# The first half of layer 0's memory keys, made in the opening instead of the routing stage

## The chip, the cores and the metric

The kernel runs on one core of a Trainium2 chip. It is one launch. The metric is the device time of that core in microseconds (us), as the median of several executions. One further execution is profiled, and all durations below come from it.

## The reference, cut to what matters

Two blocks run one after the other. The first has two layers: attention and local mixers, then a mixture of 32 experts. The second has two layers too: a hybrid mixer, then attention to 256 memory tokens. The keys and values of that last attention depend on no earlier result:

```python
mem_n = rms_norm(mem, norm_mem_w[l])                       # 256 x 1024
k = (mem_n @ wk.astype(h.dtype)).reshape(b, m, MEM_HEADS, MEM_HEAD_DIM)
v = (mem_n @ wv.astype(h.dtype)).reshape(b, m, MEM_HEADS, MEM_HEAD_DIM)
```

So the kernel may make the keys of layer l of the second block at any time before they are read. It makes them inside layer l of the first block, stores them in device memory (`kv_scratch`) and reads them back much later.

## The kernel before, in words

Everything is float32. Each engine has its own instruction list, written out in one order by hand, and semaphores tie the lists together. Large weights come as tiles of 2 MB (128 partitions x 8 chunks x 512 columns). SyncE (SP) issues them in a fixed order into `ring`, which has four slots (helper `dense`, line 1337). The load of tile g waits until TensorE (PE) has released tile g - 4.

Layer 0 of the first block goes through these stages:

- **Opening.** Four modulation tiles are multiplied with the conditioning vector (`ada`, line 617: 64 instructions of 128 columns each). VectorE (DVE) adds the bias (`add_bias`), PE turns the result to columns (`turn_mod_columns`), DVE makes scale and shift (`mod_columns`, semaphore `modc_ready`), and ScalarE (ACT) applies them to the turned stream x (`turned_stream`, line 1689) so that the products with the input weights can begin (`of_rows`, line 552).
- **Input products.** Keys and values, queries and gates for four groups of 128 tokens. ACT norms the 256 memory rows here (lines 1713 to 1719) and PE turns them between its products: one turn of the norm weights (line 686) and four of memory (`turn_memory`, through `turn`, line 540). DVE multiplies each with the norm weights of both layers (`take_memory`), and ACT writes the result to `memT_scratch`.
- **Attention** with the other modulation tiles and products as filling.
- **Output and routing.** `mixed` multiplies with the output weights, `route` (line 812) makes the logits of 128 tokens. DVE picks experts and plans the blocks of tokens. PE has short products for this plan (lines 834 to 838 and 847), and between them it makes the memory keys: `memory_keys(n)` (line 805) issues n products of 128 x 256, two instructions each. All 64 of them, 128 instructions, are made in this stage, from two ring tiles (`MEM_K`), with 8, 2, 15, 14 and 25 products at its five places. ACT copies each half bank of keys out (`keys_out`, line 1747) and writes them to `kv_scratch` (`keys_to_memory`).
- **Experts.** PE turns the gathered blocks of tokens (`turn_block`, line 867) and then runs 32 experts of three tiles each (`products`, lines 901 to 907); `up(0, 0, 0)` is the first tile. A few tiles go to borrowed places instead of the ring (`ASIDE`). DVE makes the table of output rows meanwhile, and PE has thin products for that too (`output_table`, lines 881 to 885), which also need the second turned block on DVE's way.

Ring tiles of layer 0 in order: 4 modulation tiles (0 to 3), the input tiles (4, 5, 6 and 9), 8 more modulation tiles, 4 of layer 1, 2 of output weights (20, 21), 2 of memory keys (22, 23), then the expert tiles.

The memory rows are loaded with one transfer of 1 MB after ring tile 5, and six small transfers of weight rows follow on the same queue.

## Time and profile before

| what | value |
| --- | --- |
| time, median of 3 runs | 2271.34 us (2271.28 to 2274.32) |
| profiled execution: its time | 2273.04 us |
| profiled execution: span of the core | 2271.2 us |
| PE busy | 2028.6 us (89% of the span) |
| DVE, ACT, POOL busy | 787.0, 457.1, 187.6 us |
| bytes moved | 649.57 MB, mean 286 GB/s |

The span is from the first to the last instruction on the core. A busy engine is not yet the engine that decides: PE can be busy in a stage because it is the bound there or because it has filling work while another engine is. The chain of waits tells which it is.

### The profile page before, as it was taken

What the parts mean: (1) busy time and instruction counts of PE and PEld (TensorE: products, weight loads), DVE (VectorE), ACT (ScalarE), POOL (GpSimd) and SP (SyncE); (2) the same over time, 40 slices, a digit from 0 to 9 for tenths busy, and PEclk for the clock granted to TensorE, in tenths of its full rate; (3) what the DMA queues carried; (4) which work ended last, traced back from release to release, by engine and by line L of the source; (5) the groups of instructions that cost most, each with busy time, mean ns of one, the idle gap of its engine ahead of it and who ended that gap; (6) DMA issues with size and microseconds to landing.
All of it is one profiled execution on the core that took longest, in us unless ns stands there. A gap on an engine that the chain in (4) does not pass through costs nothing.

```text
span 2271.2 us, 30298 instructions
## 1 busy us (share of the span) xinstructions
PE 2028.6 (89%) x11971; PEld 1212.6 (53%) x11972; DVE 787.0 (35%) x1835; ACT 457.1 (20%) x1059; POOL 187.6 (8%) x236
## 2 busy tenths in 40 slices
PE   6999999989977779989987777789999999999998
PEld 4566566444433335757443333345775575775574
DVE  1355574111111126657111111115466322366413
ACT  2142102111111112411211111111223122123212
POOL 2000001111111110000111111110000000000000
PEclk9999999999999999999999999999999999999999
DMA  9235669999999996499999999999342343343230
GB/s 382 112 131 225 277 234 365 423 424 425 426 426 426 425 377 255 194 394 364 422 397 424 424 426 425 426 380 360 112 168 112 112 149 116 144 168 147 90 134 19
DMA packets 66723, 649.57 MB, mean 286 GB/s; under 512 B 16252, under 2 KB 16804, under 8 KB 26672
## 3 DMA queue, kind: packets, MB, share of 16 engines
q1 hardware_dynamic: 44992, 597.89, 64.1%
q0 software_dynamic: 19408, 40.55, 4.9%
q10 hardware_dynamic: 2208, 9.52, 1.0%
q8 instruction: 82, 1.34, 0.2%
q14 instruction: 33, 0.27, 0.0%
HBM read 627.81 MB, written 47.32 MB: 297 GB/s over the span
## 4 chain that ended last, share of the span: by engine, by line
PE 64%; DMA 30%; DVE 3%; ACT 2%; issue 1%; SPq 0%; POOL 0%; DVEq 0%; POOLq 0%
DMA ring<-in_moe 24%; PE ps L901 12%; PE ps L1096 10%; PE ps L552 8%; PE ps L1110 6%; PE ps L1207 5%; PE ps L540 3%; DMA ring<-in_denseA 3%; PE ps L729 3%; PE ps L1279 3%; PE ps L907 3%; PE ps L574 2%; PE ps L805 2%; PE ps L1075 1%; PE ps L617 1%; PE ps L601 1%
## 5 line engine op out<-in xcount | busy, mean ns | idle before, releaser
L901 PE MATMUL ps<-ring,scr 128*64 128x256 f32 (+1 forms) x4624 | 637.8, 427 | 156.5 <-DMA ring<-in_moe 152.0
L901 PEld LDWEIGHTS ps<-ring,scr 128*64 128x64 f32 x4624 | 319.4, 137 | 447.6 <-DMA ring<-in_moe 210.4
L1981 DVE TENSOR_TENSOR scr<-ps,scr 128x512 f32<-128x512 f32 (+3 forms) x98 | 54.7, 558 | 550.9 <-PE ps L901 464.0
L1096 PE MATMUL ps<-ring,hT 128*128 128x512 f32 (+1 forms) x576 | 242.8, 573 | 0.0
L552 PE MATMUL ps<-ring,hT 128*128 128x512 f32 (+1 forms) x512 | 197.3, 543 | 0.5 <-ACT hT L1649 0.5
L1580 POOL DMA_INDIRECT ys_scratch<-scr,ytab x128 | 125.1, 977 | 802.3 <-DVE scr L2647 768.6
L1818 ACT ACTIVATE scr<-ps 128x512 f32<-128x512 f32 x64 | 38.2, 597 | 731.1 <-PE ps L901 666.5
L2647 DVE COPY scr<-ps 128x1024 f32<-128x1024 f32 x64 | 78.4, 1225 | 262.2 <-PE ps L901 236.6
L1096 PEld LDWEIGHTS ps<-ring,hT 128*128 128x128 f32 x576 | 106.6, 190 | 111.5 <-issue 108.6
L1649 ACT ACTIVATE scr<-ps 128x256 f32<-128x256 f32 (+2 forms) x168 | 71.3, 436 | 398.0 <-PE ps L540 398.0
L1110 PE MATMUL ps<-hT,ring 128*128 128x256 f32 x640 | 147.2, 385 | 0.0
L552 PEld LDWEIGHTS ps<-ring,hT 128*128 128x128 f32 x512 | 96.5, 191 | 91.7 <-issue 88.0
L1110 PEld LDWEIGHTS ps<-hT,ring 128*128 128x128 f32 x640 | 119.9, 192 | 18.0 <-issue 0.7
L1662 ACT ACTIVATE scr<-scr,small 128x256 f32<-128x256 f32 (+2 forms) x128 | 67.6, 528 | 51.2 <-DVE small L1985 40.9
L574 PEld LDWEIGHTS ps<-scr 128*128 128x128 f32 x512 | 65.2, 192 | 16.7 <-issue 15.6
L540 PE MATMUL ps<-cst,scr 128*128 128x128 f32 x332 | 61.0, 280 | 13.9 <-ACT scr L1662 11.5
L617 PE MATMUL ps<-ring,small 128*32 128x128 f32 x1536 | 55.1, 304 | 20.4 <-DMA ring<-in_denseA 20.4
L574 PE MATMUL ps<-scr 128*128 128x64 f32 x512 | 64.9, 272 | 3.2 <-DVE hb L1981 3.2
L729 PE MATMUL ps<-hT,ring 128*128 128x512 f32 (+1 forms) x192 | 65.8, 491 | 0.0
L1075 PE MATMUL ps<-ring,hb 128*128 128x512 f32 x128 | 58.0, 609 | 7.5 <-DMA ring<-in_denseB 7.5
L617 PEld LDWEIGHTS ps<-ring,small 128*32 128x32 f32 x1536 | 47.5, 123 | 29.3 <-issue 14.5
L1981 DVE TENSOR_TENSOR scr<-ps,cst 128x256 f32<-128x256 f32 (+2 forms) x96 | 32.8, 341 | 83.4 <-PE ps L601 72.2
(352 smaller groups left out, 2062.8 us busy)
## 6 DMA issues: line engine op xcount, KB each, us to landing
ring<-in_moe SPq DMA_DIRECT2D x183, 2048.0 KB, 16.1
ring<-in_denseB SPq DMA_DIRECT2D x46, 2048.0 KB, 7.9
ring<-in_denseA SPq DMA_DIRECT2D x36, 2048.0 KB, 16.9
modB<-mod_scratch POOLq DMA_DIRECT2D x10, 512.0 KB, 11.9
ring<-in_moe SPq DMA_DIRECT2D x5, 1024.0 KB, 14.7
S<-in_moe SPq DMA_DIRECT2D x4, 1024.0 KB, 11.2
scr<-ys_scratch SPq DMA_DIRECT2D x4, 1024.0 KB, 7.3
ring<-in_denseB SPq DMA_DIRECT2D x4, 1024.0 KB, 11.4
```

The costliest lines, as they stand in the source:

```text
L540: last = nc.tensor.transpose(bank[:, i * P:(i + 1) * P], c, ident)
L552: last = mm(bank[:, 0:cols], lhs(c), w(c), start=(c == 0), stop=(c == n - 1))
L574: last = mm(T["bank"][:, o:o + hw], sbuf_pT[:, i % 2, k, :], values(n, h, k), start=(k == 0), stop=(k == nkc(n) - 1))
L617: last = mm(bank[32 * q:32 * q + 32, 0:P], cact32[:, c, :], w[:, c, q * P:(q + 1) * P], start=(c == 0), stop=(c == DC - 1))
L729: last = mm(T["open"][:, 0:tok], w[:, c, off:off + P], hT8[:, c, 0:tok], start=(c == 0), stop=(c == DC - 1))
L901: last = mm(out, lhs(c)[:, 0:64], w(c)[:, half * q:half * (q + 1)], start=(c == 0), stop=(c == n - 1))
L1075: last = mm(bank, memV[:, c, (k % 2) * P:(k % 2 + 1) * P], w[:, c, :], start=(c == 0), stop=(c == DC - 1))
L1096: last = mm(T["open"][:, 0:cols], hT16[:, c, t * P:(t + 1) * P], w[:, c, 0:cols], start=(c == 0), stop=(c == DC - 1))
L1110: last = mm(T["open"][:, q * 256:(q + 1) * 256], w[:, c, m * P:(m + 1) * P], hT16[:, c, :], start=(c == 0), stop=(c == DC - 1))
L1207: last = mm(bank, lhs(c), w[:, c, :], start=(c == 0), stop=(c == DC - 1))
L1580: pool.indirect_dma_start(halves, bass.IndirectOffsetOnAxis(ap=ytab[:, h, b:b + 1], axis=0), y[:, h * 512:(h + 1) * 512], None, bounds_che ...
L1981: return V.tensor_tensor(out, a, b, op)
```

## The change

Half of layer 0's memory keys (one tile of key weights, 32 products) moves from the routing stage to the opening, and with it everything the keys need: the load of the memory rows, the norm, the turns and the multiplication with the norm weights. The key tile goes to `hT`, which is free then, and no longer through the ring, so every later ring tile has a number lower by one. In the routing stage 32 products stay, 8, 2, 12, 10 and 0 at the five places. The diff, cut to its core:

```diff
@@ names, order of the ring
+    opening_keys = hb[:, 0, :]
+    memory_of = [modB[:, 2 * k:2 * k + 2, :].rearrange("p a (c t) -> p (a c) t", c=4) for k in range(DEPTH)]
...
-    SEG_A = (4 + 4 + 8 + 4 + 2 + 2, 4 + 8 + 2 + 2)
+    SEG_A = (4 + 4 + 8 + 4 + 2 + 1, 4 + 8 + 2 + 2)
@@ PE, opening
+            def opening_product(m):
+
+                bank = sc_bank()
+                for q in range(2):
+                    for c in range(DC):
+                        last = mm(bank[:, q * 256:(q + 1) * 256], hT8[:, c, (2 * m + q) * P:(2 * m + q + 1) * P],
+                                  memory_of[0][:, c, :], start=(c == 0), stop=(c == DC - 1))
+                last.then_inc(sc_full, 1)
+
             if l == 0:
+                pe.wait_ge(ident_in, 16)
+                pe.wait_ge(opening_rows, 16 * 6)
+                nc.tensor.transpose(tp_bank()[:, 0:80], nmem_rows, ident[0:80, 0:80]).then_inc(tp_full, 1)
+                pe.wait_ge(mem_norm, 1)
+                for i in range(4):
+                    turn_memory(i)
+                pe.wait_ge(tp_free, T["tp"])
+                pe.wait_ge(opening_key, 16)
+                opening_product(0)
                 pe.wait_ge(c_ready, 1)
                 for j in range(4):
                     ada(g + j)
-                pe.wait_ge(ident_in, 16)
+                    if j == 1:
+                        opening_product(1)
                 turn_mod_columns()
@@ PE, queries and gates: the five turns go
-                    if t == 0:
-                        pe.wait_ge(mem_norm, 1)
-                        nc.tensor.transpose(tp_bank()[:, 0:80], nmem_rows,
-                                            ident[0:80, 0:80]).then_inc(tp_full, 1)
-                    else:
-                        turn_memory(t - 1)
...
-                    if t == 0:
-                        turn_memory(3)
-                    else:
+                    if t > 0:
                         turn_qk(t - 1)
@@ PE, routing
-            mk_at = g + 2
+            mk_at = g + 2 - (l == 0)
...
-            T["keys"] = 0
+            T["keys"] = 4 * DC if l == 0 else 0
...
-            memory_keys(3 * nt + 3 if l == 0 else 12)
+            memory_keys(12)
...
-            memory_keys(3 * nt + 2 if l == 0 else 12)
+            memory_keys(10 if l == 0 else 12)
@@ SP
-                     + [d["denseB"][l][j] for j in MEM_K])
+                     + [d["denseB"][l][j] for j in MEM_K[1 - l:]])
             if l == 0:
+                sp_.dma_start(lnB[:, :, :], d["mem_2"].rearrange("(t p) n -> p t n", p=P)).then_inc(mem_rows, 16)
+                sp_.dma_start(ident, d["consts"][:, 0:P]).then_inc(ident_in, 16)
+                sp_.dma_start(hT[:, :], d["denseB"][l][MEM_K[0]]).then_inc(opening_key, 16)
                 dense(lambda i: tiles[i], 4, baseA[l])
-                sp_.dma_start(ident, d["consts"][:, 0:P]).then_inc(ident_in, 16)
...
-                sp_.dma_start(lnB[:, :, :], d["mem_2"].rearrange("(t p) n -> p t n", p=P)).then_inc(mem_rows, 16)
@@ ACT, opening (the six loads of weight rows go from SP to ACT, ahead of the first activation)
+                act.dma_start(nmem_rows[0:16, :], d["norm_mem_w_2"].rearrange("l (c p) -> (l c) p", p=P)
+                              ).then_inc(opening_rows, 16)
...
                 act.wait_ge(c_in, 16)
                 A(ce, cact[:, :, :], ACT.Exp, scale=-1.0).then_inc(c_exp, 1)
-                T["tp"] += 1
-            act.wait_ge(modc_ready, l + 1)
...
+                act.wait_ge(mem_rows, 16)
                 for t in range(NX):
                     last = A(modB[:, t, :], lnB[:, t, :], ACT.Square, accum_out=rstd[:, t:t + 1])
...
+                for k in range(2):
+                    act.wait_ge(sc_full, T["sc"] + 1)
+                    A(opening_keys[:, k * 512:(k + 1) * 512], scb(T["sc"]), ACT.Copy).then_inc(sc_free, 1)
+                    T["sc"] += 1
+                act.wait_ge(sc_free, T["sc"])
+                act.dma_start(kv_d[l][:, 0:D], opening_keys).then_inc(key_half_out, 16)
...
-            keys_out(0)
-            keys_out(1)
-            keys_to_memory(0)
+            if l > 0:
+                keys_out(0)
+                keys_out(1)
+                keys_to_memory(0)
@@ DVE: take_memory and the copies of the weight columns go ahead of add_bias
+                dve.wait_ge(key_half_out, 16)
...
-            T["sc"] += 8
-            T["sc_free"] += 8
+            T["sc"] += 6 if l == 0 else 8
+            T["sc_free"] += 6 if l == 0 else 8
```

## Rows read from the trace of the kernel before

**Rows 1.** The page, part 4: the chain that ended last, by engine.

```profile
PE 64%; DMA 30%; DVE 3%; ACT 2%; issue 1%; SPq 0%; POOL 0%; DVEq 0%; POOLq 0%
```

**Rows 2.** Windows, opening: us, busy us (x) of PE, PEld, DVE, ACT, POOL, clock, DMA share, GB/s.

```profile
0.00:8.00 8.00, 0.00 (x0) 0.01 (x1) 2.29 (x6) 1.52 (x3) 5.90 (x14) 1.00 0.73 261
...
22.00:24.00 2.00, 2.00 (x40) 1.65 (x32) 0.00 (x0) 0.00 (x0) 0.00 (x0) 0.50 0.91 374
```

**Rows 3.** Timeline, 0 to 45 us: start us, busy us, engine, line, what, [idle before].

```profile
1.20 2.03 SPq L1337 DMA_DIRECT2D ring<-in_denseA  x4
...
9.45 3.64 PE L617 MATMUL ps<-ring,small 128*32 128x128 f32 x64 [9.45 <-DMA ring<-in_denseA]
...
25.92 3.24 PE L617 MATMUL ps<-ring,small 128*32 128x128 f32 x64 [1.81 <-DMA ring<-in_denseA]
...
31.27 5.70 ACT L1689 ACTIVATE hT<-ps,small 128x128 f32<-128x128 f32 x16 [28.70 <-DVE small L2184]
...
34.72 7.03 PE L552 MATMUL ps<-ring,hT 128*128 128x512 f32 x16
```

**Rows 4.** Timeline, 52 to 67 us, ACT: the memory rows are normed.

```profile
52.73 1.09 ACT L1713 ACTIVATE modB<-lnB 128x1024 f32<-128x1024 f32 x1
...
54.96 1.28 ACT L1715 ACT_TABLE_LOAD   x1
...
66.22 2.19 ACT L1719 ACTIVATE lnB<-lnB,small 128x1024 f32<-128x1024 f32 x2 [0.23 <-DVE small L2225]
```

**Rows 5.** Timeline, DVE: one turned group of memory is taken.

```profile
80.81 1.29 DVE L1981 TENSOR_TENSOR modB<-ps,small 128x512 f32<-128x512 f32 x2
```

**Rows 6.** The chain in order of time, 70 to 79 us: start us, us, what.

```profile
70.97 0.07 PE ps L686
...
77.95 0.44 PE ps L540 x4
```

**Rows 7.** Timeline, 180 to 294 us, PE: an ada tile, and products after thin work.

```profile
183.30 1.96 PE L617 MATMUL ps<-ring,small 128*32 128x128 f32 x64
...
277.37 15.68 PE L552 MATMUL ps<-ring,hT 128*128 128x512 f32 x32
```

**Rows 8.** Timeline, 321 to 376 us, PE: the end of the routing stage.

```profile
321.35 6.72 PE L805 MATMUL ps<-scr,ring 128*128 128x256 f32 x30
...
337.39 1.95 PE L847 MATMUL ps<-scr 128*128 128x8 f32 x16 [1.93 <-DVE scr L1981]
339.19 12.72 PE L805 MATMUL ps<-scr,ring 128*128 128x256 f32 x50
...
355.11 3.67 PE L901 MATMUL ps<-ring,scr 128*64 128x256 f32 x32 [1.24 <-DVE scr L2651]
...
366.46 3.17 PE L885 MATMUL ps<-scr 128*128 128x40 f32 x14
369.56 5.53 PE L901 MATMUL ps<-ring,scr 128*64 128x256 f32 x32
```

**Rows 9.** Timeline, 335 to 366 us, DVE.

```profile
352.19 0.59 DVE L2626 MEMSET scr<- 128x640 f32 x1 [2.79 <-PE ps L805]
...
353.98 0.69 DVE L2651 COPY scr<-ps 128x512 f32<-128x512 f32 x1 [0.60 <-PE ps L867]
...
360.26 0.69 DVE L2634 COPY scr<-ps 128x512 f32<-128x512 f32 x1 [1.61 <-PE ps L867]
```

**Rows 10.** Timeline, 325 to 380 us, SP: issues of transfers.

```profile
340.48 0.33 SPq L1370 DMA_DIRECT2D cst<-in_moe  x1
351.95 0.33 SPq L1337 DMA_DIRECT2D ring<-in_moe  x1
...
375.13 4.20 SPq L1337 DMA_DIRECT2D ring<-in_moe  x2
```

**Rows 11.** Windows of the routing stage's end, columns as in rows 2.

```profile
373.00:375.00 2.00, 2.00 (x18) 1.08 (x14) 0.00 (x0) 0.00 (x0) 0.00 (x0) 0.91 0.04 16
...
384.00:388.00 4.00, 4.00 (x38) 2.56 (x36) 1.44 (x2) 0.66 (x2) 1.96 (x2) 1.00 0.98 418
```

More of the change, by code:

```diff
@@ L625, in turn_mod_columns, with turn_memory @@
                 turn([mst[:, j, :] for j in range(4)])
-            if l == 0:
+            def turn_memory(i):
+                t, c = i // 2, 4 * (i % 2)
+                turn([lnB[:, t, (c + j) * P:(c + j + 1) * P] for j in range(4)])
+            def opening_product(m):
[5 more added lines that the diff above has]
+                last.then_inc(sc_full, 1)
+            if l == 0:
+                pe.wait_ge(ident_in, 16)
[7 more added lines that the diff above has]
+                opening_product(0)
                 pe.wait_ge(c_ready, 1)
@@ L656, in gates_in @@
                 of_rows(gc_at, t, 0, 256)
-            def turn_memory(i):
-                t, c = i // 2, 4 * (i % 2)
-                turn([lnB[:, t, (c + j) * P:(c + j + 1) * P] for j in range(4)])
             def turn_qk(t):
@@ L1700, in _ @@
             if l == 0:
+                act.dma_start(nmem_rows[0:16, :], d["norm_mem_w_2"].rearrange("l (c p) -> (l c) p", p=P)
+                              ).then_inc(opening_rows, 16)
+                for k, n in enumerate(("norm_mix_w_2", "norm_xq_w_2", "ssm_norm_w_2")):
+                    act.dma_start(nmem_rows[32 + 16 * k:48 + 16 * k, :], d[n].rearrange("l (c p) -> (l c) p", p=P)
+                                  ).then_inc(opening_rows, 16)
+                for k, n in enumerate(("ln2_g", "ln2_b")):
+                    act.dma_start(nmem_rows[16 + 8 * k:24 + 8 * k, :], d[n][0].rearrange("(c p) -> c p", p=P)
+                                  ).then_inc(opening_rows, 16)
                 act.wait_ge(c_in, 16)
                 A(ce, cact[:, :, :], ACT.Exp, scale=-1.0).then_inc(c_exp, 1)
-                T["tp"] += 1
-            act.wait_ge(modc_ready, l + 1)
-            for t in range(l, 4):
-                turned_stream(l, t)
-                if t == 1 and l > 0:
-                    root_of_row(3)
-            if l == 0:
-                act.wait_ge(mem_rows, 16 * 7)
+                act.wait_ge(mem_rows, 16)
                 for t in range(NX):
@@ L1724, in _ @@
                     act.dma_start(memT_d[k], modB[:, 2 * k:2 * k + 2, :].rearrange("p a b -> p (a b)")).then_inc(mem_out, 16)
+                for k in range(2):
[4 more added lines that the diff above has]
+                act.dma_start(kv_d[l][:, 0:D], opening_keys).then_inc(key_half_out, 16)
+                T["tp"] += 1
+            act.wait_ge(modc_ready, l + 1)
+            for t in range(l, 4):
+                turned_stream(l, t)
+                if t == 1 and l > 0:
+                    root_of_row(3)
             for t in range(4):
@@ L2184, in mod_columns, with take_memory @@
                 tell(V.tensor_copy(mx[:, 1:2], mx[:, 0:1]), modc_ready)
-            if l == 0:
+            def take_memory(i):
+                t, c = i // 2, 4 * (i % 2)
+                T["tp_free"] = 1 + i
+                dve.wait_ge(tp_full, 2 + i)
+                for k in range(DEPTH):
+                    ins = tt(memory_of[k][:, c:c + 4, t * P:(t + 1) * P],
+                             tpb(1 + i).rearrange("p (c x) -> p c x", c=4),
+                             nmem[:, k, c:c + 4].unsqueeze(2).to_broadcast([P, 4, P]), ALU.mult)
+                    tell(ins, tp_free) if k == 1 else go(ins)
+                done()
+            if l == 0:
+                dve.wait_ge(tp_full, 1)
+                step(V.tensor_copy(nmem.rearrange("p l c -> p (l c)"), tpb(0)[:, 0:16]))
+                step(V.tensor_copy(wcol.rearrange("p k l c -> p (k l c)"), tpb(0)[:, 32:80]))
+                tell(V.tensor_copy(ln2c.rearrange("p k c -> p (k c)"), tpb(0)[:, 16:32]), tp_free)
+                T["a2d"] += 1
+                dve.wait_ge(act_to_dve, T["a2d"])
+                by_act(ts(rstd[:, 0:NX], rstd[:, 0:NX], 1.0 / D, EPS, ALU.mult, ALU.add))
+                V.reciprocal(rstd[:, 0:NX], rstd[:, 0:NX]).then_inc(dve_to_act, 1)
+                for i in range(4):
+                    take_memory(i)
                 dve.wait_ge(bias_first, 16 * 4)
@@ L2190, in _ @@
                 tell(V.tensor_copy(mx[:, 1:2], mx[:, 0:1]), cols_ready)
-                mod_columns(0, 1)
+                mod_columns(0, 6)
                 dve.wait_ge(const_in, 16)
+                T["sc"], T["sc_free"] = 2, 2
+                dve.wait_ge(key_half_out, 16)
             def take_kv(t):
```

40 lines of the change are left out of this document (4 added, 36 removed).

## The prediction

> **What bounds the kernel now.** I read the chain that ended last first, by engine: 64% of the span is PE and 30% transfers [rows 1]. In order of time it changes hands three times around this change.
>
> In the opening it is a transfer chain: PE waits for each of the four modulation tiles, and the last one's products start at 25.92 and end at 29.16 us [rows 3]. In the first 8 us the transfers moved 261 GB/s, later in the opening 374 [rows 2]. The reader is to see that PE is idle for much of this time, which is what makes the opening look like free room.
>
> From 34.72 us to the routing stage the chain is PE's, product behind product, and the turns of the memory rows lie on it with 0.44 us each [rows 6].
>
> At the end of the routing stage PE and DVE hand the chain to each other. PE's fills end at 339.19 + 12.72 = 351.9 us; DVE had then waited 2.79 us for them [rows 8, 9]. The expert stage behind is set by transfers once these run without a pause: 418 GB/s in 384 to 388 us, but only 16 GB/s in 373 to 375 us [rows 11]. So the stream that sets the end of the expert stage begins with the tile issued at 375.13 us, and that issue waits for PE to finish the third expert tile, at 369.56 + 5.53 = 375.1 us [rows 8, 10]. The question is how much later or earlier this one issue comes.
>
> **The opening, step by step.** New work stands before the modulation tiles on PE, and in program order PE can't pass it.
>
> The memory rows (1.05 MB) are first on SP's queue. The first tile, twice as large, was issued at 1.20 and used at 9.45 us [rows 3]; at 261 GB/s, 1.05 MB take 4.0 us. With the issue and about 1 us of latency they are there at about 6.3 us (estimate). ACT's six issues before its first activation are over by then: an issue costs about 0.5 us (2.03 us for four [rows 3]), so 3 us for the six.
>
> Then ACT squares (54.96 - 52.73 = 2.23 us), loads a table (1.28), takes the root, waits for DVE's reciprocal (about 0.5 together, an estimate) and scales (2.19) [rows 4]: 6.2 us, to 12.5. PE turns the first group (0.6), and DVE takes four groups of 1.29 us, with gaps 1.4 [rows 5]: to 18.7 us. PE waits for all four before its first key product.
>
> A key product group (`opening_product`) is 32 instructions of 256 columns. Thirty of them and the gap behind took 6.72 us [rows 8], so 7.0 us for 32, twice: 14.0. PE has been nearly idle for 18 us, so it starts slow. The nearest row of dense work behind thin work is 277.37: 32 instructions of 512 columns took 15.68 us, where 16 of them took 7.03 [rows 3, 7], that is 1.6 us more. I add 1.6.
>
> The four modulation tiles then find PE at full clock: 1.96 us each instead of 3.24 to 3.64 [rows 3, 7], 7.8 in all. End: 18.7 + 14.0 + 1.6 + 7.8 = 42.1 us, against 29.16. **Opening: +12.9 us.** All behind it (bias, turn, columns, ACT's scaling, the first key and value product) keeps its 5.6 us (34.72 - 29.16).
>
> Is it rather the transfers? Ahead of the tiles now lie 3.2 MB more, 7.7 us at 418 GB/s; the last tile comes at 33.6 us, or, as ACT writes 2.1 MB of `memT_scratch` beside it (5.0 us), at 38.6. PE wants it at 40.1. So the transfers alone would cost 7.7 us, and the rest is PE's program order. The key and value tile is the next danger. Its issue waits for the first `ada` to release a slot, at 29.3 us instead of 13.1 [rows 3]. It is then behind x: 38.6 + 2.5 (x) + 5.0 + 1.2 (half a megabyte of keys going out) = 47.3 us, wanted at 42.1 + 5.6 = 47.7. Hidden by 0.4 us, with nothing to spare. Context and constants come behind it and are wanted 7 us later.
>
> PE's clock deserves a closer look. The granted clock reads 1.00 up to 8 us and 0.50 (1.2 GHz) in 22 to 24 us [rows 2], but the first modulation tile, at 9.45 us, took 3.64 us and a later one 1.96 [rows 3, 7]. Durations like the later slow ones say that PE was at 1.2 GHz there too, and that the 1.00 before the first record is not to be trusted. The Trainium skill says the same, in "TensorE: Matmul & The Clock Gate", Part 1 (the HAM clock gate): in its words "the default state is throttled, and activity releases the throttle". By that rule both dense stretches that now follow an idle PE (the first key products and the restart after the routing) are charged for a slow start; taken from the clock column alone neither would be, and the sum would be about 3.5 us lower.
>
> **What goes from the input products.** Four turns of 0.44 us and one of 0.07 [rows 6]: **-1.8 us**, all on PE's chain. DVE's four takes and ACT's norm lay under PE's products there (PE's row has no gap), so their going gives nothing.
>
> **Attention** is as before, shifted. Its ring tiles keep numbers and slots, and their waits are tied to PE's releases, so they shift too.
>
> **The routing stage.** 32 products (64 instructions, 14 us) go, but PE used them as filling:
> - DVE's wait of 2.79 us for PE's last keys, and its 0.60 us for the turned block behind it [rows 9], go: -3.4. It is no more, because DVE is busy with its own plan until 349.4 us (352.19 - 2.79), and the gathered rows have to land too.
> - The fill before the thin products of line 847 shrinks from 14 to 10 products, so PE is idle for 3.9 us instead of 1.93 [rows 8] and likely at 1.2 GHz when they come. These are bound by weight loads: at full clock 1.95 us for 16, while thin ones at half clock took 3.17 for 14 (line 885) [rows 8]. At the latter rate 16 take 3.6: bounds 0 and +1.7. I take +1.3, nearer to the slow row, since the idle is twice as long.
> - PE is then idle for 10 us instead of 0.9, so the first expert tile starts slow: 5.53 us as at 369.56 instead of 3.67 [rows 8]: +1.9. It counts, because DVE's output table waited 1.61 us for the block that is turned right behind this tile [rows 9].
>
> **Routing: -3.4 + 1.3 + 1.9 = -0.2 us.** Bounds: -3.4 (no slow clock) and +2.0 (1.7, and a first tile wholly at half speed, 3.7 more).
>
> The ring's shift by one loads expert tile 3 right behind the issue at 340.48 instead of 351.95 [rows 10]. That is 11 us earlier, but the transfers have a pause at 373 to 375 us anyway, so the head start only lengthens the pause.
>
> **Sum:** 12.9 - 1.8 - 0.2 = +10.9 us. On the profiled execution, 2273.04 + 10.9 = 2283.9 us; the median of the runs is 1.7 us under that execution, so 2282.2 us for the median (+0.48%). Less than 0.2% (4.5 us) can't be told from no change here.
>
> **The rivals.**
> - *R1, opening at half clock.* If PE stays at 1.2 GHz through the whole first key group, as it stayed in 22 to 24 us between modulation tiles [rows 2], that group costs 7.0 more instead of 1.6: +5.4, 2287.6 us. For it: the opening of before never got warm between tiles. Against it: PE had pauses there, and here none.
> - *R2, the key and value tile is late.* The margin is 0.4 us on an estimate of 47. If ACT's writes and SP's loads get in each other's way by 10%, or the tile's slowest part lags, PE waits some 4 us: 2286 us. The Trainium skill, "DMA: Bandwidth & Descriptors", Queues, rings and completion order, says that each DMA engine takes turns between the queues that have work; that is the sharing behind the 5.0 us above, and no row here shows it.
> - *R3, not slower: the expert stream starts early.* If what sets the expert stage's end were the whole stream from the first tile issues, the 11.5 us (351.95 - 340.48) [rows 10] would come off: 12.9 - 1.8 - 11.5 = -0.4, about 2271 us. For it: the stage is transfer-bound for hundreds of microseconds. Against it: the pause of 16 GB/s. It decides if the issue that was at 375.13 comes over 6.6 us earlier, counted from the end of attention.
> - *R4, a milder case.* PE keeps its clock over the gaps in routing (-3.4) and the memory rows land 1 us earlier: +6.7, 2278 us.
>
> **How the numbers follow.** The forecast as it stands 0.50, R1 0.12, R2 0.15, R4 0.13, R3 0.10. The lower bounds of opening and routing together give 10.4 - 1.8 - 3.4 = +5.2 (opening with no slow start and the rows 1 us early), or 2276.5; the upper end is R1 with a late tile, 2290. Range 2276 to 2290. R3, half of its chance for a real gain, and a little of R4 lie below it. Faster 0.05, same 0.08, slower 0.87.
>
> **What the changed profile would show.** The first key group at about 19 us on PE, 8 to 9 us long; the last modulation tile's products end at about 42 us; `modc_ready` is 13 us later; no wait for the ring tile at the first key and value product; DVE's pause before its clearing of the last block gone; a slow clock at line 847 and at the first expert tile; the stream's issue of before's 375.13 at about 386 us. The forecast is wrong if the memory rows or the reciprocal come much later than 10 us, if the gathered rows rather than DVE set the start of the experts, or if the expert stage shortens between that issue and its end.

## The result, and the profile after

The changed kernel takes 2299.6 us (median of 4 runs, 2298.63 to 2300.83), the kernel before 2271.31 us (4 runs, 2271.16 to 2274.32). The medians are 28.3 us apart, where I forecast 10.9. The ratio on record is 1.0113, with a 95% interval of 1.0096 to 1.0129, so the kernel is slower. The profiled execution has a span of 2297.7 us, 26.5 more than before's 2271.2, and I divide these 26.5 us below.

Part 4 of its page, the chain that ended last by engine, answers to [rows 1]: one point more of PE, two less of transfers.

```profile
PE 65%; DMA 28%; DVE 4%; ACT 2%; issue 1%; SPq 0%; ACTq 0%; POOL 0%; DVEq 0%; POOLq 0%
```

The timeline of the opening answers to [rows 3]:

```profile
3.59 0.30 ACTq L1717 DMA_DIRECT2D scr<-in_ln_b  x1
...
6.65 1.06 ACT L1723 ACTIVATE modB<-lnB 128x1024 f32<-128x1024 f32 x1 [1.21 <-DMA lnB<-in_mem]
...
11.06 0.37 PE L647 MATMUL ps<-cst,scr 80*128 80x80 f32 x1 [11.06 <-DMA scr<-in_ln_b]
11.54 0.17 DVE L2223 COPY small<-ps 128x16 f32<-128x16 f32 x1 [5.00 <-PE ps L647]
...
12.20 0.17 DVE L2009 TENSOR_SCALAR small<-small 128x2 f32<-128x2 f32 x1
12.40 0.20 ACT L1725 ACTIVATE small<-small 128x2 f32<-128x2 f32 x1 [2.27 <-DVE small L2009]
...
12.84 2.19 ACT L1729 ACTIVATE lnB<-lnB,small 128x1024 f32<-128x1024 f32 x2 [0.23 <-DVE small L2229]
...
21.54 8.87 PE L640 MATMUL ps<-modB,hT 128*128 128x256 f32 x32 [1.53 <-DVE modB L2004]
30.34 3.70 PE L620 MATMUL ps<-ring,small 128*32 128x128 f32 x128
33.97 7.17 PE L640 MATMUL ps<-modB,hT 128*128 128x256 f32 x32
41.08 3.70 PE L620 MATMUL ps<-ring,small 128*32 128x128 f32 x128
...
50.27 2.31 PE L555 MATMUL ps<-ring,hT 128*128 128x512 f32 x5
```

The window ends at 52 us and cuts the last row. Read it from the bottom up. From 21.54 us on PE has no gap until the last modulation tile ends at 44.78, and the first key and value product comes 5.49 us later without a wait for its ring tile. What is late is the start, and the two long waits above it name why: PE waited until 11.06 for the last small row of weights, issued at 3.59, and ACT waited 2.27 us for DVE, which did its three copies of that turn before the statistics of the norm.

The end of the routing stage, the same view, answers to [rows 8 to 10]:

```profile
356.83 3.58 PE L863 MATMUL ps<-scr 128*128 128x8 f32 x16 [3.66 <-DVE scr L2004]
360.52 0.17 DVE L2538 CAST slot_tok<-ps 128x8 int32<-128x8 f32 x1 [3.74 <-PE ps L863]
...
361.71 1.02 POOL L1574 DMA_INDIRECT hb<-tok_scratch,slot_tok  x1 [22.31 <-DVE small L2539]
...
361.93 25.31 SPq L1353 DMA_DIRECT2D ring<-in_moe  x3
...
370.65 0.59 DVE L2644 MEMSET scr<- 128x640 f32 x1 [0.20 <-DVE ovid L2588]
...
374.03 1.94 PE L883 MATMUL ps<-cst,hb 128*128 128x128 f32 x8 [13.62 <-DMA hb<-tok_scratch,slot_tok]
...
377.21 5.03 PE L917 MATMUL ps<-ring,scr 128*64 128x256 f32 x32 [1.24 <-DVE scr L2669]
...
382.28 20.17 SPq L1353 DMA_DIRECT2D ring<-in_moe  x4
...
392.11 6.10 PE L917 MATMUL ps<-ring,scr 128*64 128x256 f32 x32
```

DVE's pause is gone, as forecast, and DVE is through at 371.8 us. PE waits on for the gathered rows. They were issued at 361.71 and used at 374.03, 12.3 us later. In the kernel before the gather (line 1565) was issued at 340.63 and PE, busy with keys, took the rows at 352.81, behind a wait of 0.89 us for ACT and none for them. The first block's rows come in four gathers. Their times from issue to landing, in the kernel before and in the changed one, are

```profile
DMA to landing us min/median/max: 7.3/7.3/7.4
DMA to landing us min/median/max: 12.2/12.4/12.4
```

The windows, columns as in [rows 2]:

```profile
0.00:8.00 8.00, 0.00 (x0) 0.01 (x1) 2.29 (x6) 2.87 (x6) 5.88 (x14) 1.00 0.74 256
8.00:24.00 16.00, 7.03 (x23) 5.20 (x24) 6.04 (x13) 4.51 (x6) 0.00 (x0) 1.00 1.02 413
...
213.00:230.00 17.00, 14.92 (x160) 11.20 (x159) 9.91 (x28) 3.71 (x12) 1.21 (x2) 0.51 1.00 428
...
356.00:380.00 24.00, 8.31 (x38) 6.71 (x40) 14.31 (x59) 3.71 (x8) 4.80 (x5) 0.50 0.82 317
...
397.00:399.00 2.00, 2.00 (x22) 1.17 (x20) 0.00 (x0) 0.74 (x2) 0.00 (x0) 0.98 0.00 0
```

The pause of the stream before it runs through, [rows 11], is still there (0 GB/s in 397 to 399 us). And two long stretches have a granted clock of 0.5, that is 1.2 GHz. One, of 24 us, lies around the wait for the gather. The other lies at the end of attention (around the fillings 18 and 19 of its 32 units), which the change doesn't touch. Before, the same place reads

```profile
199.00:206.00 7.00, 4.84 (x61) 3.35 (x64) 5.90 (x16) 1.95 (x6) 0.00 (x0) 0.52 1.01 433
206.00:236.00 30.00, 27.43 (x464) 21.93 (x456) 21.82 (x68) 10.03 (x34) 4.61 (x8) 1.00 1.01 422
```

so PE got 2.4 GHz back after about 7 us there and after 17 here. In both kernels PE pauses twice in this place. The fall comes between the two pauses:

```profile
198.03 1.08 PE L574 MATMUL ps<-scr 128*128 128x64 f32 x8 [2.32 <-DVE hb L1981]
...
203.38 3.26 PE L617 MATMUL ps<-ring,small 128*32 128x128 f32 x64 [2.04 <-DMA ring<-in_denseA]
```

and after

```profile
211.71 1.08 PE L577 MATMUL ps<-scr 128*128 128x64 f32 x8 [2.32 <-DVE hb L2004]
...
217.07 3.64 PE L620 MATMUL ps<-ring,small 128*32 128x128 f32 x64 [2.06 <-DMA ring<-in_denseA]
```

That is not the only slow stretch of this stage. From the first scores to the first output product the windows read, before and after,

```profile
111.37:246.32 134.95, 126.04 (x1276) 84.16 (x1277) 75.74 (x208) 48.96 (x116) 6.96 (x12) 0.96 0.51 209
125.05:267.35 142.30, 133.89 (x1277) 89.84 (x1278) 75.74 (x208) 48.98 (x116) 7.88 (x14) 0.90 0.54 221
```

The traces' clock records in them add up to 10.2 us at 1.2 GHz before and 27.3 us after.

**Where the 26.5 us are.** I took the start of the same instruction in both traces, place after place, and subtracted:

| place | before | later by | the step | forecast |
| --- | --- | --- | --- | --- |
| first key and value product | 34.72 | 15.55 | +15.6 | +12.9 |
| first attention scores | 111.37 | 13.68 | -1.9 | -1.8 |
| first output product | 246.32 | 21.03 | +7.3 | 0 |
| thin products of line 847 (863) | 337.39 | 19.44 | -1.6 | 0 |
| DVE reads them | 339.44 | 21.08 | +1.6 | +1.3 |
| first expert tile | 355.11 | 22.10 | +1.0 | -3.4 |
| memory values, end of the experts | 835.14 | 23.24 | +1.1 | +1.9 |
| end | 2271.2 | 26.5 | +3.3 | 0 |

Nothing after the experts of layer 0 is changed. The last 3.3 us go with more time at half clock there: 30.2 us against 23.9 before, some of it in layer 1's routing. I don't count them as a cost of the change: two further profiles of the changed kernel (`after_again` and `after_third`, below) have +1.4 and -2.5 us in this step. In them the input products give -0.4 and -0.3 instead of -1.9, attention costs +5.4 twice, the step to the thin products is +0.1 twice, and the one up to the memory values -0.8 and -0.7. The opening (+17.0 twice), DVE's reading (+1.6) and the first expert tile (+1.0 and +1.2) are in all three.

### The profile page after: what moved, and what is told of

It is laid out like the page before. It is cut to its first block, busy times and chain, and to the rows that moved or that the text cites. A ratio compares the mean times of both kernels' runs of the same rounds, so it can differ in the third digit from the quotient of the medians.

```text
span 2297.7 us, 30301 instructions
## 1 busy us (share of the span) xinstructions
PE 2040.8 (89%) x11971; PEld 1219.0 (53%) x11972; DVE 786.9 (34%) x1835; ACT 456.8 (20%) x1059; POOL 187.2 (8%) x236
## 3 DMA queue, kind: packets, MB, share of 16 engines
q8 instruction: 82, 1.34, 0.2%
## 4 chain that ended last, share of the span: by engine, by line
PE 65%; DMA 28%; DVE 4%; ACT 2%; issue 1%; SPq 0%; ACTq 0%; POOL 0%; DVEq 0%; POOLq 0%
DMA ring<-in_moe 23%; PE ps L917 13%; PE ps L1112 10%; PE ps L555 8%; PE ps L1126 6%; PE ps L1223 5%; PE ps L543 3%; PE ps L743 3%; PE ps L1295 2%; PE ps L923 2%; PE ps L577 2%; PE ps L620 2%; PE ps L1091 1%; PE ps L604 1%; DMA ring<-in_denseA 1%
## 5 line engine op out<-in xcount | busy, mean ns | idle before, releaser
L1126 PEld LDWEIGHTS ps<-hT,ring 128*128 128x128 f32 x640 | 120.0, 192 | 17.9 <-issue 0.7
L543 PE MATMUL ps<-cst,scr 128*128 128x128 f32 x332 | 62.1, 284 | 13.7 <-ACT scr L1671 11.5
L543 PEld LDWEIGHTS ps<-cst,scr 128*128 128x128 f32 x332 | 42.0, 153 | 37.4 <-ACT scr L1671 20.0
L923 PE MATMUL ps<-ring,scr 128*128 128x512 f32 x128 | 57.1, 599 | 4.5 <-DMA ring<-in_moe 4.5
## 6 DMA issues: line engine op xcount, KB each, us to landing
ring<-in_denseA SPq DMA_DIRECT2D x36, 2048.0 KB, 15.6
```

The costliest lines, as they stand in the source:

```text
L543: last = nc.tensor.transpose(bank[:, i * P:(i + 1) * P], c, ident)
L923: last = mm(ps[:, bank, :], lhs(c), w(c), start=(c == 0), stop=(c == n - 1))
L1126: last = mm(T["open"][:, q * 256:(q + 1) * 256], w[:, c, m * P:(m + 1) * P], hT16[:, c, :], start=(c == 0), stop=(c == DC - 1))
```

## The experiments

The expectations name theories. **A** is this division taken at its word: 15.5 us of opening, of which the late weight row and DVE's order are about 2; a later start that by itself can lengthen the half-clock stretch at attention's end; and a gather that is slow because the early load of expert tile 3 runs beside it. Its rivals, which each expectation gives with their numbers, put the loss elsewhere: in the moved work or the ring's order rather than in the later start, in noise of the clock alone, or, for the routing stage, in nothing (taking the keys out there gains their whole time).

Ratios are to the kernel before on the same chip. There its median was 2273.4 to 2275.8 us, over single executions of 2268.1 to 2278.3. "Shift" is the table's "later by", in the one profiled execution of each kernel.

**1. Idle time alone.** In the kernel before, DVE clears `hT` a few times ahead of `modc_ready`, and nothing else is changed.

```diff
+                if k == 0:
+                    for _ in range(4):
+                        step(V.memset(hT[:, 0:3880], 0.0))
                 tell(V.tensor_copy(mx[:, 1:2], mx[:, 0:1]), modc_ready)
```

`idle8` has 2 of 4096 columns, `idle12` 4 of 3300, `idle14` and `idle14_again` 4 of 3880. A clearing and its gap took 4.4, 3.6 and 4.2 us, so they put in some 9, 14 and 17 us, more than the labels and the expectations say.

> The same with two clears, about 7.2 us of idle. Theory A: the loss over the shift depends on the length of the shift in no regular way, anything from -3 to +10 us beside 7.2. Theory B: 2278.5 us.

> The kernel before with nothing but idle time: VectorE clears a free tile four times (about 13.6 us) just before it gives the first columns, so everything behind the opening starts about 13.6 us later, as it does in the changed kernel, and no work is moved. Theory A (the later start shifts where TensorE's granted clock falls to half, and that costs several us on top): attention and the modulation tiles behind it show the half-clock stretches of the changed kernel, and the total is 7 to 11 us more than the shift, about 2292 to 2296 us. Theory B (the extra loss comes from the moved work itself: other transfers, other semaphores): the total is the shift alone, about 2285 us.

> The kernel before with about 13.6 us of idle in the opening, once more. Theory A (a later start alone can bring the long stretch): in this or the next run the profile shows 17 us at half clock at attention's end, with 5 us or more lost there. Theory B (the moved work is needed for it): 0.6 us lost there as in the first run.

> The same with about 11.6 us of idle. Theory A and B as for the run before; without the long stretch 2271.3 + 11.6 to 15, so 2283 to 2286 us.

| kernel | median us | ratio (interval) | shift at key/value | at scores | at output product | span |
| --- | --- | --- | --- | --- | --- | --- |
| idle8 | 2282.39 | 1.0041 (1.0027 to 1.0055) | 8.05 | 9.21 | 9.58 | +9.4 |
| idle12 | 2289.98 | 1.0066 (1.0042 to 1.0090) | 14.60 | 16.61 | 14.99 | +17.6 |
| idle14 | 2290.96 | 1.0068 (1.0049 to 1.0088) | 17.16 | 17.92 | 18.49 | +21.2 |
| idle14_again | 2292.87 | 1.0082 (1.0058 to 1.0107) | 15.54 | 16.10 | 23.48 | +18.9 |

A delay of the opening is paid in full. No later stage takes it back, and each span grew by 1.3 to 4 us more than its shift at the first key and value product. Part of that is PE's clock behind the idle: 17 us at half clock from about 34 to 36 us in `idle12` and both `idle14`, 10 us in `idle8`. The totals of two of them met neither theory's number (2291.0 us for `idle14`, between 2285 and 2292; 2290.0 for `idle12`, above the 2286 without a long stretch), in part because the clearings were longer than planned.

`idle14_again` is the telling one: with no work moved and the ring as before it lost 7.4 us in attention, as the changed kernel did, with the same clock:

```profile
215.50:232.00 16.50, 14.37 (x155) 11.04 (x158) 9.81 (x28) 3.71 (x12) 1.21 (x2) 0.50 1.01 430
```

So neither the moved work nor the ring's new order is needed for the long stretch. `idle14`, the same code, had the short one (+0.6 us), so a delay allows it and doesn't force it.

**2. One half of the change alone.** `opening_only` and `opening_again` are the same code: all of the change's opening, and the routing stage with its 64 products and its ring order as before (32 of the products are made twice). `routing_only` is the kernel before with the changed routing stage and ring order; half of layer 0's memory keys is not made in it.

```diff
@@ opening_only, opening_again (against the changed kernel)
-            T["keys"] = 4 * DC if l == 0 else 0
+            T["keys"] = 0
-            memory_keys(12)
+            memory_keys(3 * nt + 3 if l == 0 else 12)
-            memory_keys(10 if l == 0 else 12)
+            memory_keys(3 * nt + 2 if l == 0 else 12)
@@ routing_only (against the kernel before)
+            T["keys"] = 4 * DC if l == 0 else 0
-            memory_keys(3 * nt + 3 if l == 0 else 12)
+            memory_keys(12)
-            memory_keys(3 * nt + 2 if l == 0 else 12)
+            memory_keys(10 if l == 0 else 12)
-                     + [d["denseB"][l][j] for j in MEM_K])
+                     + [d["denseB"][l][j] for j in MEM_K[1 - l:]])
```

> The changed opening with all 64 key products also left in the routing stage as before (the first half is made twice). Theory A (the routing half of the change costs little by itself, the opening and the clock behind it cost nearly all): about 2271 + 13.7 + 7 = 2292 us, less a few us where the routing stage is no longer idle. Theory B (the emptied routing stage costs as much as the opening): about 2285 us.

> The changed opening with all key products also left in the routing stage, run once more. Its four times before fell in two groups (2287 and 2296 to 2299), and its profile had no 17.1 us stretch at half clock at the end of attention. Theory A (the stretch is drawn by how the fall lies to the work, whatever the kernel): this profile may have it, and its times fall in two groups again. Theory B (the changed ring order causes it): it never has it, and its slow group has another cause.

> The opening of before, and the routing stage of the changed kernel: half of layer 0's memory keys is not made at all (the other half is written twice). Theory A (TensorE is idle there, so its clock falls, and the rows of the first block land later beside the early expert tile): no gain from 14 us less TensorE work, -1 to +3 us, about 2272 us. Theory B (my forecast's bounds): -3.4 to +2.0, near -0.2. Theory C (the work that goes is worth its length): 2258 us.

The opening alone took 2291.43 us (1.0087, 1.0062 to 1.0113) and 2291.79 (1.0070, 1.0048 to 1.0092), with spans of +13.7 and +19.3. The two differ almost wholly in attention: from scores to output product one lost 0.7 us and the other 5.7. So the same code draws the short stretch or the long one. With the short one the span grew by 13.7 us, close to the opening's own 16.1 less 1.9 of input products. In both, tile 3 was issued 11 to 12 us behind the first gather, as in the kernel before, and the gathers landed 6.6 to 7.1 us after their issue.

The time at 1.2 GHz between the first scores and the first output product accounts for what attention costs, in every profile without idle products there:

| us at 1.2 GHz | profiles | attention, against before |
| --- | --- | --- |
| 6.8 | idle12, routing_only | -1.6, -1.2 |
| 10.2 | before, idle8, idle14, opening_only | 0, +0.4, +0.6, +0.7 |
| 23.9 | opening_again and five with the whole change | +5.3 to +5.7 |
| 27.3 | idle14_again, the changed kernel's first profile | +7.4, +7.3 |

The same amount of slow time costs the same, whether work was moved or not. The first profile of the changed kernel lost 1.9 us more than the other two, with one further fall of 3.4 us.

`routing_only` took 2277.9 us (10 runs, ratio 1.0014, 1.0004 to 1.0023), 4.0 us above the median of before, though PE had 14 us less to do. Its profiled execution is the fastest of the ten (2274.49 us). Shifts: -1.8 at the thin products, +1.6 at the first expert tile, +2.7 at the end of the experts, span +1.5. Its timeline:

```profile
335.63 3.58 PE L849 MATMUL ps<-scr 128*128 128x8 f32 x16 [3.66 <-DVE scr L1986]
...
340.50 1.02 POOL L1567 DMA_INDIRECT hb<-tok_scratch,slot_tok  x1 [22.30 <-DVE small L2526]
340.72 27.30 SPq L1339 DMA_DIRECT2D ring<-in_moe  x3
...
353.52 1.94 PE L869 MATMUL ps<-cst,hb 128*128 128x128 f32 x8 [14.31 <-DMA hb<-tok_scratch,slot_tok]
...
356.70 6.33 PE L903 MATMUL ps<-ring,scr 128*64 128x256 f32 x32 [1.24 <-DVE scr L2656]
```

The reader is to see the same three lines as in the changed kernel: thin products at 3.58 us, a load of 2 MB issued 0.2 us behind the gather, and 13.0 us from the gather to its use. The theory that the stage gains the time of the removed products (about 2258 us) falls, and the routing half is a small loss of its own.

**3. The terms of the changed kernel, one at a time.** `after_again` and `after_third` are the changed kernel, unchanged; the first of them ran on the chip of the three edits, the second on another.

```diff
@@ after_hold: SP keeps expert tile 3 back until the first gather has landed
+            if l == 0:
+                sp_.wait_ge(rows_in[0], 16)
             for at in range(2 if l > 0 else 3, 3 * AHEAD + 3 * UNROLL - 1):
@@ after_norm: DVE, the norm's two operations ahead of the three copies
-                dve.wait_ge(tp_full, 1)
-                step(V.tensor_copy(nmem.rearrange("p l c -> p (l c)"), tpb(0)[:, 0:16]))
...
                 V.reciprocal(rstd[:, 0:NX], rstd[:, 0:NX]).then_inc(dve_to_act, 1)
+                dve.wait_ge(tp_full, 1)
+                step(V.tensor_copy(nmem.rearrange("p l c -> p (l c)"), tpb(0)[:, 0:16]))
...
@@ after_warm: idle products of 256 columns where the keys are gone: 3, 8 and 16 products
+            def keep_busy(n):
+                if l == 0:
+                    for i in range(n):
+                        mm(av_bank_[:, 0:256], ident, cst[:, 0:256], start=True, stop=True)
+            keep_busy(3)
...
             memory_keys(10 if l == 0 else 12)
+            keep_busy(8)
...
             memory_keys(8 * DC - T["keys"])
+            keep_busy(16)
```

> The changed kernel once more, unaltered, on the same chip as the next three, so that they have a partner and the spread of its own executions is seen. If the stretches at half clock are drawn anew in each execution, its times spread over several us (2290 to 2301) as those of the kernel with the changed opening alone did (2286.8 to 2298.7); if they belong to the program, it stays at 2299 to 2301.

> The changed kernel, a third time. If it always has the long stretch: 2298 to 2302 us in all executions. If not: one or more executions near 2291, and perhaps a profile with 6.8 us at half clock and less than 1 us lost at attention's end.

> The changed kernel, with VectorE serving the norm of the memory rows first and copying the weight columns after it. In the changed kernel the copies stood first, and so the norm waited for the last small transfer of weight rows (used at 11.06 us). Theory A (this wait is the part of the opening that I left out): the first key product starts 2 to 3 us earlier than 21.5 us, and the first key and value product at about 47.5 instead of 50.3 us. Theory B (the opening's end is set by the modulation tiles): it stays at 50.3.

> The changed kernel, with SyncE holding expert tile 3 back until the rows of the first block have landed. Theory A (that tile's 2 MB, now issued at once, share the transfer engines with the gather and made it land after 12.2 instead of 7.4 us): the gather lands in 7 to 9 us, and the first expert tile starts 2 to 4 us earlier after the thin products of the plan. Theory B (the gather is slow for another reason): no difference there.

> The changed kernel, with TensorE kept busy where the removed key products had been: 3, 8 and 16 products of 128 x 256 on constants into a free bank, read by nobody. Theory A (its granted clock falls because it is idle there, which costs 1.65 us at the thin products of the plan, and about 2 at the first expert tile): the 16 thin products take about 1.95 instead of 3.60 us, the first expert tile 3.7 to 4.5 instead of 5.03, and the time is 2 to 4 us lower. Theory B (the clock falls there whatever TensorE does): no change, or later by the added work.

| kernel | median us | ratio (interval) | key/value | scores | output product | thin | DVE reads | expert tile | span |
| --- | --- | --- | --- | --- | --- | --- | --- | --- | --- |
| after_again | 2299.66 | 1.0113 (1.0085 to 1.0141) | 17.00 | 16.56 | 22.00 | 22.11 | 23.75 | 24.72 | +25.3 |
| after_third | 2295.18 | 1.0089 (1.0063 to 1.0115) | 17.01 | 16.68 | 22.10 | 22.21 | 23.85 | 25.04 | +21.9 |
| after_norm | 2290.85 | 1.0079 (1.0057 to 1.0102) | 13.46 | 11.60 | 17.15 | 17.27 | 18.91 | 20.05 | +17.0 |
| after_hold | 2289.71 | 1.0069 (1.0043 to 1.0096) | 15.44 | 13.57 | 19.19 | 19.31 | 20.95 | 17.79 | +20.0 |
| after_warm | 2295.69 | 1.0096 (1.0076 to 1.0116) | 17.15 | 16.45 | 21.79 | 22.14 | 22.14 | 23.42 | +26.0 |

*Norm first.* ACT no longer waits for the late row; the two lines of its timeline are

```profile
10.95 2.19 ACT L1729 ACTIVATE lnB<-lnB,small 128x1024 f32<-128x1024 f32 x2 [0.23 <-DVE small L2225]
...
11.45 0.37 PE L647 MATMUL ps<-cst,scr 80*128 80x80 f32 x1 [11.45 <-DMA scr<-in_ln_b]
```

The scaling starts 1.9 us earlier (10.95 for 12.84), and the first key and value product 2.1 us earlier than in the first profile of the changed kernel. (The two other profiles have that product 1.5 us later still, because their first key group took 9.93 and 10.03 us for 8.87.) The row itself was as late as before, so it was DVE's order that made it cost something. Why the row took 7.3 us to land isn't tested.

*Tile 3 held back.*

```profile
360.39 0.17 DVE L2540 CAST slot_tok<-ps 128x8 int32<-128x8 f32 x1 [3.75 <-PE ps L863]
...
368.26 0.33 SPq L1353 DMA_DIRECT2D ring<-in_moe  x1
...
368.38 1.94 PE L883 MATMUL ps<-cst,hb 128*128 128x128 f32 x8 [8.09 <-DMA hb<-tok_scratch,slot_tok]
...
372.90 5.31 PE L917 MATMUL ps<-ring,scr 128*64 128x256 f32 x32 [2.58 <-DVE scr L2671]
```

From DVE's reading to the first turned block it is 8.0 us, where the changed kernel has 13.5. The step to the first expert tile is -3.2 us, where it is +1.0 to +1.2 in the three profiles of the changed kernel. That is 4.2 us that the early load cost in front of the experts. About half of it lasts: from the first output product to the issue that starts the stream (375.13 us before) it is 128.8 us in the kernel before, 130.8 to 131.0 in the three profiles of the changed kernel and 128.7 here. That -3.2 is nearly the -3.4 of the prediction is chance: PE still waits 8.09 us for the gather, and the priced wait is another one. The Trainium skill, "DMA: Bandwidth & Descriptors", Queues, rings and completion order, has engines take turns between queues with work, which fits: the gather took 12.2 us to land with 2 MB on another queue behind it, 6.7 us with that load held back.

*Idle products.* The thin products are at full clock again (1.95 us, and DVE reads them no later behind their start than in the kernel before, where the changed kernel is 1.6 us later). The gather was as slow as in the changed kernel, so the block came no earlier: a warm PE waits as long. The first expert tile stayed slow too (5.31 us), against the 3.7 to 4.5 that I had expected, for PE waited 6.87 us ahead of its block and its clock was down from 371.6 us on. The median is inside the spread of the changed kernel's.

**4. The end of attention.** Five idle products of 256 columns go ahead of each of the fillings 18 and 19. They fill the second pause there, the wait for the ring tile. The first one stays, because they come behind it:

```profile
214.23 1.79 PE L577 MATMUL ps<-scr 128*128 128x64 f32 x8 [2.31 <-DVE hb L2012]
...
217.53 4.23 PE L762 MATMUL ps<-cst 128*128 128x256 f32 x10
```

So no run tests what the first pause does.

```diff
@@ before_tail, after_busy: in the filling of attention, layer 0
+                    if i in (18, 19):
+                        busy(5)        # 5 x mm(acc(T["acc"])[:, 256:512], ident, cst[:, 0:256])
@@ before_busy18: before_tail, 3 idle products before the output table, and
-            memory_keys(3 * nt + 2 if l == 0 else 12)
+            memory_keys(18 if l == 0 else 12)
@@ after_best: after_norm + after_hold + after_warm + after_busy, 3 idle products before the output table
```

> The changed kernel with the same ten idle products in the same two pauses. All five profiles of kernels with the changed opening and the changed ring order had a stretch of 17.1 us at half clock here, which cost 4.9 to 7.4 us between the start of attention and the first output product, where it is 0.7 us or less in the others. Theory A (that stretch starts from these pauses): it is 6.8 us or less, and the first output product comes at the shift of attention (+13.5 to 17), not 5 to 7 us above it; the median falls by about 5 us, to about 2294. Theory B (the changed order of transfers causes it): it stays, 2299 us.

> The kernel before, with ten products of 128 x 256 on constants, read by nobody, in the two pauses of TensorE at the end of the attention stage (where it waits for the last attention block and for a ring tile, near 196 and 202 us). Theory A (the granted clock falls at the end of attention because TensorE pauses there, and how soon it comes back is a matter of how the fall lies to the following work): the fall near 199 us goes or is shorter, and the first output product starts 0 to 2 us earlier. Theory B (the clock there doesn't depend on the pauses): no change, or up to 1 us later by the added work.

> The kernel before, with the same idle products at the end of attention and before the output table, and its own key products spread anew over the routing stage: 18 instead of 14 in the pause before the thin products of the plan, so 21 instead of 25 at the end. Theory A (TensorE's last keys hold up the experts by 2.8 us, its slow clock costs some more): the first expert tile starts 1.7 us earlier for the keys, the tile behind the table takes 3.7 instead of 5.5 us, together 2 to 5 us under the kernel before, about 2268 us. Theory B (transfers set the end anyway): 2271 us.

> The changed kernel with all that the runs so far point to: norm first on VectorE, expert tile 3 held back until the first block's rows have landed, and idle products in TensorE's pauses at the end of attention, in the routing stage and before the output table. If the losses add: opening -2.1, attention's end -5, routing -4 to -6, so 11 to 13 us under the changed kernel, 2286 to 2289 us, and still 13 to 16 us above the kernel before, because the opening's 13 us remain.

| kernel | median us | ratio (interval) | key/value | scores | output product | expert tile | span |
| --- | --- | --- | --- | --- | --- | --- | --- |
| after_busy | 2295.74 | 1.0096 (1.0079 to 1.0112) | 16.90 | 16.20 | 18.91 | 20.80 | +24.7 |
| before_tail | 2274.18 | 1.0005 (0.9996 to 1.0013) | 0.40 | 0.41 | 1.53 | -0.04 | +1.1 |
| before_busy18 | 2272.76 | 0.9999 (0.9991 to 1.0008) | 0.28 | 0.28 | 4.63 | 1.34 | +1.0 |
| after_best | 2281.72 | 1.0042 (1.0027 to 1.0056) | 13.50 | 11.63 | 14.25 | 11.45 | +10.4 |

In `after_busy` the clock at attention's end is back after 7 us (0.60 in 213 to 220, 0.94 in 220 to 230 us), and attention costs 2.7 us instead of 5.4 to 7.4. The total is 3.9 us under the changed kernel's first median and 0.6 above its third, so no gain in the total is shown. In the kernel before, whose stretch is short anyway, the same products gain nothing. `before_busy18`, with its keys spread anew, was to reach 2268 us and didn't: from the first output product to the end of the experts it is 4.9 us shorter, but attention took 4.35 us more, with 13.7 us at 1.2 GHz in three stretches in spite of the idle products. So they don't make the clock safe, and no version here beats the kernel before. `after_best` takes all the repairs together: 2281.72 us, 13.5 to 17.9 us under the changed kernel's three medians, on other chips, and below the 2286 to 2289 that I had expected. It is still 0.42% over the kernel before. What is left, +10.4 us of span, is by its row the opening's 13.5, less 1.9 of input products, plus 2.6 in attention, less 2.8 up to the first expert tile (where the removed products now do give something) and less 1.1 behind it.

## Why the prediction was right in direction and wrong in size

**Opening, +12.9 forecast, +15.6 measured.** The step that failed is "waits for DVE's reciprocal (about 0.5 together, an estimate)". The wait for DVE ahead of the root was 2.27 us and the one for the reciprocal 0.23 more, and the norm was done at 15.03 instead of 12.5. I had priced the issues of the six small transfers (3 us) and not when the last lands (7.3 us behind its issue, in use at 11.06), nor that DVE's list has its three copies ahead of the norm. `after_norm` shows it: 2.1 us. The rest held. The squares began at 6.65 for 6.3. Two key groups and four modulation tiles took 23.24 us for 23.4 forecast, with the first group 1.7 us above the second (8.87 and 7.17) for 1.6; in the two other profiles it is 2.8 and 2.9 us above, about a fifth of the way from my 1.6 to R1's 7.0. The tail took 5.49 for 5.6.

The slow start came as priced although the windows read a clock of 1.00 in 8 to 24 us. The key group that begins at 21.54 is the slower one all the same. The clock records of this trace begin at 25.0 us, so the column says nothing of the time before. The Trainium skill, "TensorE: Matmul & The Clock Gate", Part 1 (the HAM clock gate), has PE throttled until activity releases it, which agrees with 8.87 us for the first group and 7.17 for the second. The column read alone would have been 1.6 us short.

**Input products, -1.8 forecast, -1.87 measured.** Right in the first profile. In the two others it is -0.4 and -0.3, because there PE had 3.4 us at 1.2 GHz from about 51 us on.

**Attention, "as before, shifted".** This is the largest miss, and the step that failed is that a shifted stage takes as long as before: +7.3 us in the profiled execution, +5.4 in each of the two other profiles. Its instructions are the same. What changed is how long PE was at 1.2 GHz in it: 27.3 us (23.9 in the two others) instead of 10.2, most of the rise in the stretch at the two pauses, 17 us instead of 7. I had read [rows 7], a slow stretch in this very kernel, and priced slow starts only where the change empties PE, not where PE already pauses. That a delay can bring it is shown by `idle14_again`, and that it needs no change of code by the pair `opening_only` and `opening_again`.

Whether this change makes the long stretch likelier than any other delay stays open. All six profiles of the changed kernel and its variants without `busy` have it, two of the eight of the kernel before, the idle ones and the halves. But the six share most of their instructions up to that place, and one execution each is no frequency. Why PE stayed slow longer in one execution than in another isn't shown either.

**Routing, -0.2 forecast, -1.6 + 1.6 + 1.0 + 1.1, so +2.2 (23.24 - 21.03) from the output product on to the end of the experts.**
- Thin products, +1.3: +1.64 measured (3.58 us for 16). Right, near the bound of 1.7.
- DVE's wait gone, -3.4: the wait went and the gain didn't come (+1.0). This is the step "and the gathered rows have to land too", which I wrote and then didn't price. They became the bound: 13.62 us of waiting on PE, ended by the transfer. With tile 3 held back the step measured -3.2, still bound by the gather.
- The sentence on tile 3, "the head start only lengthens the pause", is half right. The pause is there (0 GB/s in 397 to 399 us) and the head start gives nothing behind it, but in front of it it costs 4.2 us.
- First expert tile slow, +1.9: 5.03 us for 3.67, and the tile behind the table 6.10 for 5.53. Together 1.9; the step measured +1.1. In the two other profiles the first tile took 6.55 and 6.50 us, but the one behind the table only 3.67, and the step measured -0.8 and -0.7. The slow first tile is right; that it lasts to the end of the experts isn't shown.
- The -1.6 before the thin products is not the change's: it is before's own slow stretch of line 552 [rows 7], which this execution didn't have. It is +0.1 in the two others.

**The rivals.** R1 (first key group at half clock throughout) is wrong, 8.87 to 10.03 us for the 14 that it needs. R2 (late key and value tile) is wrong: no wait at the first key and value product. R3 (not slower, the stream starts early) is wrong; the issue of before's 375.13 was made at 398.25 us, 23.1 us later (I had forecast about 386), and the pause remained. R4 (milder) is wrong on both points. The range missed by 9.6 us at its upper end because I let each cost vary by itself and had no term for the clock anywhere outside the edited stages.

## What to carry to other kernels

Idle time of an engine in an opening is not free room when program order puts the new work ahead of what the whole chain waits for: here 14 us of moved products cost 15.6 us in front and gained nothing where they were taken from, because they had been the filling of a stage that others set. When a change takes filling away, price the next releaser (here the gather, with what is issued beside it) and not only the wait that goes. And where PE is dense but for two pauses of some 2 us, two executions of the same code can differ by 5 to 7 us in what the clock costs there, so compare changes of half a per cent stage by stage and over several executions.

## What the runs showed of the hardware that I had not expected

- The same instructions at the same two pauses (2.32 us, then 2.04 to 2.06 us in the kernel before and the changed one) ran 7 us at 1.2 GHz in some executions and 17 us in others. From the first scores to the first output product that is -1.6 to +0.7 us against +5.3 to +7.4, in kernels without idle products there.
- Executions of one kernel on one chip differed by up to 12 us (`opening_only`, 2286.75 to 2298.72). The changed kernel's lie between 2290.35 and 2302.02 over its three sets of runs, at mean clocks of 0.978 to 0.984.
- An indirect gather was in use 12.3 to 13.0 us after its issue with a load of 2 MB issued 0.2 us behind it, and 6.8 us after it when that load waited (361.58 to 368.38). From issue to landing it took 12.2 to 12.4 us in the changed kernel and 7.3 to 7.4 in the kernel before.
- A small transfer issued at 3.59 us, the last of six, was in use only at 11.06 us (7.3 us by the chain of waits), while 256 GB/s went to the large loads beside it.
- Sixteen thin products of 8 columns, with weight loads all but back to back, took 1.95 us at full clock and 3.58 at half, 1.84 times as long. A modulation tile took 1.96 and 3.64, 1.86 times as long.
